# The router product of a mixture-of-experts layer on four column quarters of TensorE

## The chip, the core and the metric

The kernel runs on one core of one Trainium2 chip. The metric is the time of one execution on the device in microseconds, as the median of several runs; profiles are of one execution each.

## What is computed

The reference is one layer of an encoder over 2048 tokens of 1024 channels: a mixer block (spatial gating, a long convolution and cross-attention) and then a mixture of 16 experts in which each expert chooses its 256 tokens. The change lies in the router of the experts, the first line below:

```python
def expert_choice_moe(h, w_router, w1, w3, w2):
    B, L, D = h.shape
    cap = EC_CAPACITY * L // N_EXPERTS
    aff = jax.nn.softmax((h @ w_router).astype(jnp.float32), axis=-1)
    gates, idx = lax.top_k(jnp.swapaxes(aff, 1, 2), cap)
    ...

    x = x + merged @ w_out[l]
    h = rms_norm(x, norm2_g[l])
    x = x + expert_choice_moe(h, w_router[l], w1[l], w3[l], w2[l])
```

Here h has 2048 rows of 1024, and w_router is 1024 by 16. All of it is float32.

## The kernel before

The program is written out engine by engine; each engine runs its own list of instructions in the order of the code and waits on counting semaphores. Its stages follow one another: a set-up (filter network, first norm and transposes), the projections of the mixer, the convolution, the merge with its output projection, the router, the choice of tokens, and the 16 experts.

The router stage works on 4 groups of 4 tiles, a tile being 128 tokens. The rows come in order of time as follows.

- VectorE scales the rows of a group with their norm (`rows`, line 2136, into the eight buffers `h2_t`). GpSimd's queue stores each tile to memory (line 800), and a buffer is written again only when its store has landed. SyncE's queue loads the unscaled rows ahead.
- TensorE transposes each tile in 8 pieces of 128x128 (line 1223) into two PSUM banks. ScalarE copies one bank to SBUF (line 1587), VectorE the other (line 2165), so that `h2_turned` holds a group with channels on partitions: 8 slices of 128 channels by 512 tokens.
- The router product (line 1231) of group g - 1 stands on TensorE behind the transposes of the first tile of group g. It is 8 products, one for each slice of 128 channels, each with 16 columns of weights and 512 tokens, which add up in the first 16 partitions of one PSUM bank, `aux[0]`. A float32 product is executed as two passes, and the profile counts passes.
- ScalarE copies the logits to SBUF (line 1596), after the copy of the third tile of group g. TensorE turns them by four transposes, one for each tile (line 1238), into `aux[1]`, where tokens lie on partitions and experts along the row. VectorE takes the maximum and subtracts it (lines 2145, 2146), ScalarE takes the exponential (line 1601), VectorE divides by the sum (`share`).
- Beside this ScalarE squares the rows of the group after (line 1574), two tiles behind the copy of the first tile and two behind that of the second, then takes the root (line 1578).

The loop of TensorE in `tensor_router` sets the order around the change: for each tile n of group g its transposes, then, at n = 0, the product of the group before, and, at n = 2, the turn of its logits. `w_router` is one of nine constants that GpSimd's queue loads at the start (`CONSTS`, line 649); TensorE waits once for all nine. Elsewhere, in the convolution, the kernel has products that use part of the array: lines 1269 and 1270 contract 64 partitions each, the lower and the upper half, into different banks, and line 1276 writes two products of 64 columns to the lower and the upper 64 partitions of one bank.

Of the kernel before, what the change touches and what calls it, by code (L numbers as in the profile page):

```python
# [23 lines left out]
ACT = mybir.ActivationFunctionType  # L24
# [3 lines left out]
P = 128  # L28
D, SEQ, MEM = 1024, 2048, 256
KT = D // P  # L30
# [30 lines left out]
E, CAP, FF = 16, 256, 1024  # L61
# [76 lines left out]
FREE2 = len(setup_order()) - 1 + 24 * NCH  # L138
FREE3 = FREE2 + 32 + 96 + 16
AUX3 = 12 * NCH + 64 + 16  # L140
ROUTER_MS = SEQ // P + 2
LAST_MS = ROUTER_MS + NCH

# [12 lines left out]
def layout(nc):  # L156

    b = Names()
# [23 lines left out]
    after_bias, at[0] = at[0], g2_at  # L182
    b.g2_row = put("g2_row", [D])
    assert at[0] == after_bias
    b.w_router = put("w_router", [KT, E])
    b.halo = put("halo", [12, 2])
    b.small = put("small", [128])
    phase = at[0]
# [444 lines left out]
def pool_program(nc, pool, b, s, d, t, out):  # L633
# [9 lines left out]
    pool.memset(b.ones, 1.0).then_inc(s.zeros_ready, 1)  # L643
    pool.wait_ge(s.zeros_ready, 3)
    pool.memset(b.halo, 0.0).then_inc(s.zeros_ready, 1)
    tables = [b.ident, b.w_spatial, b.w_router, b.w4, b.dft_h, b.g1_row, b.mg_row, b.bs_row, b.hy_bias]
    for name, buffer in zip(CONSTS, tables, strict=True):
        src = t["c_" + name]
        pool.dma_start(buffer[0:src.shape[0]], src).then_inc(s.consts_loaded, 16)
# [21 lines left out]
    for n in range(19):  # L671
        if n + 4 < 18:
            load_x(n + 4)
        if n >= 2 and n % 2 == 0 and n <= 16:

            g = n // 2 - 1
# [534 lines left out]
def tensor_router(pe, b, s):  # L1211

    for g in range(NCH + 1):
        for n in range(TT):
            tile = g * TT + n
            if g < NCH:
                pe.wait_ge(s.h2_ready, tile + 1)
                if tile >= 2:
                    pe.wait_ge(s.turned2_act, tile - 1)
                    pe.wait_ge(s.turned2_dve, tile - 1)  # L1220
                for h in range(2):
                    for k in range(4):
                        mm = pe.transpose(b.main[2 * (n % 2) + h][:, k * P:(k + 1) * P], b.h2_t[:, tile % RT, (4 * h + k) * P:(4 * h + k + 1) * P], b.ident)
                    mm.then_inc(s.turned2_full, 1)
            if n == 0 and g:
                pe.wait_ge(s.turned2_act, g * TT)
                pe.wait_ge(s.turned2_dve, g * TT)
                if g > 1:
                    pe.wait_ge(s.logits_copied, g - 1)
                for k in range(KT):  # L1230
                    mm = pe.matmul(b.aux[0][0:E], b.w_router[:, k, :], b.h2_turned[:, (g - 1) % 2, k, :], start=k == 0, stop=k == KT - 1)  # L1231
                mm.then_inc(s.logits_full, 1)
            if n == 2 and g:
                pe.wait_ge(s.logits_copied, g)
                if g > 1:
                    pe.wait_ge(s.shifted_ready, g - 1)
                for t in range(TT):
                    mm = pe.transpose(b.aux[1][:, t * E:(t + 1) * E], b.logits[0:E, (g - 1) % 2, t * P:(t + 1) * P], b.ident[0:E, 0:E])
                mm.then_inc(s.logits_turned, 1)


# [326 lines left out]
def scalar_router(act, b, s):  # L1568

    def square(tile):  # L1570
        act.wait_ge(s.rows_in[tile % RT], 16 * (tile // RT + 1))
        if tile:
            act.wait_ge(s.r_ssq, tile)
        act.activation(b.x2_square, b.x2_in[tile % RT], ACT.Square, accum_out=b.r_stat[:, 0, tile:tile + 1]).then_inc(s.r_ssq, 1)

    def root(g):
        act.wait_ge(s.ms_ready, ROUTER_MS + g + 1)
        act.activation(b.r_stat[:, 2, g * TT:(g + 1) * TT], b.r_stat[:, 1, g * TT:(g + 1) * TT], ACT.Sqrt).then_inc(s.sqrt_done, 1)

    for g in range(NCH + 1):  # L1580
        for n in range(TT):
            tile = g * TT + n
            if g < NCH:
                act.wait_ge(s.turned2_full, 2 * tile + 1)
                if n == 0 and g > 1:
                    act.wait_ge(s.logits_full, g - 1)
                act.activation(b.h2_turned[:, g % 2, 0:4, n * P:(n + 1) * P], b.main[2 * (n % 2)].rearrange("p (k c) -> p k c", k=4), ACT.Copy
                               ).then_inc(s.turned2_act, 1)
            if g < NCH - 1 and n < 2:
                square((g + 1) * TT + 2 * n)  # L1590
                square((g + 1) * TT + 2 * n + 1)
            if g < NCH - 1 and n == 1:
                root(g + 1)
            if n == 2 and g:
                act.wait_ge(s.logits_full, g)
                act.activation(b.logits[0:E, (g - 1) % 2], b.aux[0][0:E], ACT.Copy).then_inc(s.logits_copied, 1)
            if n == 3 and g:
                act.wait_ge(s.shifted_ready, g)
                if g > 2:
                    act.wait_ge(s.aff_ready, g - 2)  # L1600
                act.activation(b.expo[:, (g - 1) % 2], b.shifted[:, (g - 1) % 2], ACT.Exp).then_inc(s.expo_ready, 1)
# [679 lines left out]
def inputs_of(x, mem, norm1_g, w_in, gate_b, sgu_ln_g, sgu_ln_b, sgu_w, sgu_b, hy_conv_w, hy_conv_b, hy_f_w1, hy_f_b1,  # L2281
              hy_f_w2, hy_f_b2, hy_f_w3, hy_f_b3, hy_f_w4, hy_f_freq, hy_bias, mem_norm_g, w_kv, w_branch, w_out,
              norm2_g, w_router, w1, w3, w2, final_g):

    c = constants()
    r = {"x": x[0], "mem": mem[0]}
    cols_of = lambda v: v.reshape(-1, P).T
    twice = lambda v: np.concatenate([v, v])[:, None]
    r["c_cols"] = np.concatenate([
        cols_of(sgu_ln_g[0]), cols_of(sgu_ln_b[0]), cols_of(gate_b[0]), *(cols_of(hy_conv_w[0, k]) for k in range(3)),  # L2290
        cols_of(hy_conv_b[0]), twice(hy_f_b1[0]), twice(hy_f_b2[0]), twice(hy_f_b3[0]), twice(hy_f_freq[0])], axis=1)
    diag = np.zeros((3, P, P), np.float32)
    diag[0, 0:33, 0:64] = diag[0, 33:66, 64:128] = hy_f_w1[0]
    diag[1, 0:64, 0:64] = diag[1, 64:128, 64:128] = hy_f_w2[0]
    diag[2, 0:64, 0:64] = diag[2, 64:128, 64:128] = hy_f_w3[0]
    r["c_mlp_w"] = diag.transpose(1, 0, 2)
    r["c_w4"] = np.concatenate([hy_f_w4[0][:, :HYW], hy_f_w4[0][:, HYW:]])
    r["c_w_spatial"] = sgu_w[0].transpose(2, 0, 1)
    r["c_bs_row"] = np.broadcast_to(sgu_b[0][None], (P, GRP, P))
    r["c_hy_bias"] = hy_bias  # L2300
    r["c_w_router"] = w_router[0].reshape(KT, P, E).transpose(1, 0, 2)
    r["c_g1_row"] = np.broadcast_to(norm1_g, (P, D))
    r["c_mg_row"] = np.broadcast_to(mem_norm_g, (P, D))
    for k in ("ident", "feat", "dft_h"):
        r["c_" + k] = c[k]
    for k in ("decay", "fft_tables", "dft_last"):
        r[k] = c[k]
    w = w_in[0]
    st = lambda at: stationary(w[:, at:at + P])[None]
    r["wkv_blocks"] = np.concatenate([stationary(w_kv[0][:, h * P:(h + 1) * P])[None] for h in range(4)] + [moving(w_kv[0][:, 512:])])  # L2310
    start = {"q": 2560, "x1": 1536, "v": 2048, "gate_u": 0, "x0": 1024}
    r["p1_blocks"] = np.concatenate([moving(w[:, 512:1024]) if name == "gate_v" else st(start[name] + j * P) for name, j in P1_STEPS])
    blocks = []
    for p in range(4):
        for n in range(3):
            blocks += [st(3072 + n * D + (2 * p + g) * P)[0] for g in range(2)]
            wb = w_branch[0, n][:, 2 * p * P:(2 * p + 2) * P]
            blocks.append(wb.reshape(4, P, 2, P).transpose(1, 2, 0, 3).reshape(P, BLK))
    r["p3_blocks"] = np.concatenate([np.stack(blocks), moving(w_out[0])])
    moe = np.empty((E * MOE_BLOCKS, P, BLK), np.float32)  # L2320
    for e in range(E):
        at = e * MOE_BLOCKS
        for n, w in enumerate((w1, w3)):
            moe[at + n:at + 16:2] = w[0, e].reshape(KT, P, 8, P).transpose(2, 1, 0, 3).reshape(8, P, BLK)
        moe[at + 16:at + 24] = moving(w2[0, e])
    r["moe_blocks"] = moe
    r["gf_row"] = np.broadcast_to(final_g[None], (P, D))
    f = np.float32
    r["t_iota"] = np.broadcast_to(np.arange(CAP, dtype=f)[None], (P, CAP))
    r["t_ones"] = np.ones((P, P), f)  # L2330
    r["t_lower"] = np.triu(np.ones((P, P), f), 1)
    r["t_same"] = np.kron(np.eye(E, dtype=f), np.ones((8, 8), f))
    r["t_bits"] = np.broadcast_to(np.array([1, 2, 3], f) * f(2.0 ** (BITS - 2)), (P, 3))
    r["t_ids"] = np.stack(np.broadcast_arrays(np.arange(TILES, dtype=f)[None], np.arange(P, dtype=f)[:, None]), axis=2)
    r["p3_next"] = np.stack([r["p3_blocks"][:4]] * 3 + [moe[:4]])
    r["g2_row"] = np.broadcast_to(norm2_g, (P, D))
    return {k: np.ascontiguousarray(v) for k, v in r.items()}
# [15 lines left out]
```

## Time and profile before

| | |
|---|---|
| median of 3 runs | 3427.06 us (3424.40 to 3430.41) |
| the profiled execution | 3427.2 us, of it 3425.5 us span |
| mean granted clock of TensorE | 0.962 |
| TensorE busy | 3115.0 us, 91% of the span |
| VectorE, ScalarE busy | 1844.5 us, 1351.0 us |
| line 1231, router product | 64 passes, in four bursts of 16 |
| line 1238, turn of the logits | 16 passes, in four turns of 4 |

The span is what the profiler saw between the first and the last instruction; the execution's own time is a little longer. A granted clock of 1.0 is 2.4 GHz and one of 0.5 is 1.2 GHz; a value between is a mean over a stretch with both. In a row of the trace, PE is TensorE's matmul, PEld its weight load, DVE is VectorE, ACT is ScalarE, POOL is GpSimd. What stands in brackets behind a row is the idle time of the engine before it and what ended it.

### The profile page before, as it was taken

The numbers are of one execution on the slowest core, as the hardware profiler recorded it, in microseconds if no ns is written. First come the engines' busy times: TensorE is split into PE (matmuls) and PEld (weight loads), VectorE is DVE, ScalarE is ACT, GpSimd is POOL, SyncE is SP. The second block draws the span as 40 slices with busy tenths as digits, with TensorE's granted clock in tenths as the row PEclk, the third lists the DMA queues.
The fourth block names the chain that finished last, engine by engine and source line by source line (L and its number), as shares of the span: only waits on it lengthen the run. The fifth ranks groups of instructions, "written<-read, shape, count | busy, mean of one in ns | idle before, by whom it ended". The sixth has DMA issues, their size and how long they took to land.

```text
span 3425.5 us, 47740 instructions
## 1 busy us (share of the span) xinstructions
PE 3115.0 (91%) x16859; PEld 2530.7 (74%) x16860; DVE 1844.5 (54%) x2588; ACT 1351.0 (39%) x1930; POOL 284.9 (8%) x400
## 2 busy tenths in 40 slices
PE   5889999999477899999999998569999999999997
PEld 2577777777222688788888886269999999999996
DVE  7555656565133335334334335466666666666774
ACT  3633333333343323223323224224454444444654
POOL 2100000000001100000001001000010000001021
PEclk9999999999698899999999999779999999999998
DMA  5933333334696634434425326336666666767895
GB/s 186 368 106 107 119 104 117 112 109 130 185 278 238 219 99 132 164 94 159 142 93 177 125 92 218 136 109 202 202 206 212 214 198 202 212 208 247 294 303 183
DMA packets 163662, 599.55 MB, mean 175 GB/s; under 512 B 19007, under 2 KB 19647, under 8 KB 158703
## 3 DMA queue, kind: packets, MB, share of 16 engines
q1 hardware_dynamic: 115968, 406.29, 36.5%
q0 software_dynamic: 47568, 191.59, 17.1%
q8 instruction: 79, 1.29, 0.1%
q14 instruction: 47, 0.38, 0.0%
HBM read 495.04 MB, written 104.86 MB: 175 GB/s over the span
## 4 chain that ended last, share of the span: by engine, by line
PE 77%; DVE 9%; DMA 6%; issue 4%; ACT 3%; POOL 0%; POOLq 0%; SPq 0%; DVEq 0%; ACTq 0%
PE psum L916 23%; PE psum L918 23%; PE psum L917 23%; DMA fft_in<-a_u_scratch 2%; PE psum L1269 1%; PE psum L1231 1%; PE psum L957 1%; ACT w_hi L1306 1%; PE psum L1113 1%; DMA piece<-br_scratch 1%; DMA acc_scratch<-y_late,idx_late 1%; DVE xs L1715 1%; DMA acc_scratch<-y_t,idx_late 1%; PE psum L951 1%; DVE small L1813 1%
## 5 line engine op out<-in xcount | busy, mean ns | idle before, releaser
L1651 DVE TENSOR_TENSOR w_lo<-w_raw,w_hi 128x1024 fp32r<-128x1024 f32 x664 | 812.2, 1224 | 750.6 <-ACT w_hi L1306 733.2
L1306 ACT ACTIVATE w_hi<-w_raw 128x1024 fp32r<-128x1024 f32 x664 | 698.3, 1053 | 372.6 <-PE psum L918 348.1
L916 PE MATMUL psum<-xin_lo,w_hi 128*128 128x256 f32 x2048 | 582.4, 284 | 8.1 <-DVE w_lo L1651 6.5
L918 PE MATMUL psum<-xin_hi,w_lo 128*128 128x256 f32 x2048 | 581.5, 284 | 0.0
L916 PE MATMUL psum<-h_lo,w_hi 128*128 128x512 f32 x1408 | 562.4, 399 | 20.5 <-DVE w_lo L1651 6.2
L917 PE MATMUL psum<-xin_hi,w_hi 128*128 128x256 f32 x2048 | 579.2, 283 | 0.0
L917 PE MATMUL psum<-h_hi,w_hi 128*128 128x512 f32 x1408 | 558.6, 397 | 0.0
L918 PE MATMUL psum<-h_hi,w_lo 128*128 128x512 f32 x1408 | 558.2, 396 | 0.0
L916 PEld LDWEIGHTS psum<-xin_lo,w_hi 128*128 128x128 f32 x2048 | 388.8, 190 | 9.4 <-DVE w_lo L1651 6.7
L917 PEld LDWEIGHTS psum<-xin_hi,w_hi 128*128 128x128 f32 x2048 | 388.7, 190 | 0.6
L918 PEld LDWEIGHTS psum<-xin_hi,w_lo 128*128 128x128 f32 x2048 | 387.7, 189 | 0.0
L916 PEld LDWEIGHTS psum<-h_lo,w_hi 128*128 128x128 f32 x1408 | 266.2, 189 | 85.4 <-DVE w_lo L1651 6.6
L918 PEld LDWEIGHTS psum<-h_hi,w_lo 128*128 128x128 f32 x1408 | 265.7, 189 | 64.8
L917 PEld LDWEIGHTS psum<-h_hi,w_hi 128*128 128x128 f32 x1408 | 266.0, 189 | 61.3
L1540 ACT ACTIVATE sig<-psum,cols 128x512 f32<-128x512 f32 x96 | 66.1, 689 | 384.6 <-PE psum L918 384.6
L916 PE MATMUL psum<-w_lo,hid_hi 128*128 128x512 f32 x512 | 207.0, 404 | 0.0
L918 PE MATMUL psum<-w_hi,hid_lo 128*128 128x512 f32 x512 | 202.3, 395 | 0.0
L917 PE MATMUL psum<-w_hi,hid_hi 128*128 128x512 f32 x512 | 201.9, 394 | 0.0
L916 PE MATMUL psum<-br_lo,w_hi 128*128 128x512 f32 x384 | 152.6, 397 | 10.4 <-DVE br_lo L2198 10.4
L917 PE MATMUL psum<-br_hi,w_hi 128*128 128x512 f32 x384 | 152.4, 397 | 0.0
L918 PE MATMUL psum<-br_hi,w_lo 128*128 128x512 f32 x384 | 152.2, 396 | 0.0
L2185 DVE TENSOR_TENSOR fft_y<-psum,fft_h 128x512 f32<-128x512 f32 x64 | 44.3, 692 | 145.2 <-ACT fft_h L1610 143.8
(346 smaller groups left out, 4150.3 us busy)
## 6 DMA issues: line engine op xcount, KB each, us to landing
w_raw<-in_moe_blocks_dram SPq DMA_DIRECT2D x380, 512.0 KB, 4.1
w_raw<-in_p_blocks_dram SPq DMA_DIRECT2D x260, 512.0 KB, 3.5
piece<-br_scratch POOLq DMA_DIRECT2D x30, 512.0 KB, 6.0
hT_scratch<-h_stage POOLq DMA_DIRECT2D x5, 2048.0 KB, 13.1
piece<-hT_scratch POOLq DMA_DIRECT2D x20, 512.0 KB, 8.8
a_h_scratch<-ah_stage POOLq DMA_DIRECT2D x8, 1024.0 KB, 7.4
h_raw<-hT_scratch POOLq DMA_DIRECT2D x16, 512.0 KB, 6.6
a_u_scratch<-au_stage POOLq DMA_DIRECT2D x8, 1024.0 KB, 9.6
```

Of the source, the lines that this page charges most:

```text
L916: pe.matmul(o, a[0], c[1], start=first, stop=False)
L917: pe.matmul(o, a[0], c[0], start=False, stop=False)
L918: return pe.matmul(o, a[1], c[0], start=False, stop=last)
L951: mm = pe.transpose(m[:, k * P:(k + 1) * P], b.xs[:, (n - 1) % 2, (4 * h + k) * P:(4 * h + k + 1) * P], ident)
L957: pe.matmul(m, b.dft_h, b.kt[:, t2 % 2, :], start=True, stop=True).then_inc(s.main_full, 1)
L1113: mm = pe.transpose(b.turned[:, k * P:(k + 1) * P], b.gathered[:, h, (4 * half + k) * P:(4 * half + k + 1) * P], b.ident)
L1231: mm = pe.matmul(b.aux[0][0:E], b.w_router[:, k, :], b.h2_turned[:, (g - 1) % 2, k, :], start=k == 0, stop=k == KT - 1)
L1269: pe.matmul(next_aux(), b.fft_c[0:F1, q, j % 4, 0:P], b.fft_in[0:F1, q, j % 4, :], start=True, stop=True).then_inc(s.aux_full, 1)
L1306: act.activation(b.whi[slot], b.raw[slot], ACT.Copy).then_inc(s.hi_ready, 1)
L1540: act.activation(b.sig[:, aux.n % 4, :], b.main[main.n % 4], ACT.Sigmoid, bias=b.cols[:, col:col + 1]).then_inc(s.main_free, 1)
L1651: dve.tensor_tensor(b.wlo[slot], b.raw[slot], b.whi[slot].bitcast(F32), ALU.subtract).then_inc(s.w_ready, 1)
L2185: dve.tensor_tensor(b.fft_y[:, j % Y_RING, :], b.aux[(aux.n - 1) % 2], b.fft_h[:, j % 2, :], ALU.mult).then_inc(s.aux_free, 1)
```

## The change

The weights of the router are padded from 16 to 32 columns with zeros. Product k writes to the quarter k mod 4 of the 128 partitions of `aux[0]`: slices 0 and 4 to partitions 0 to 31, 1 and 5 to 32 to 63, and so on, so that each quarter holds a partial sum over two slices, in its first 16 partitions; the other 16 are zero. ScalarE copies all 128 partitions. The four transposes become four matmuls with a constant of 128 by 16, four unit matrices above each other, which turn the logits and add the four partial sums in one step. That constant is loaded behind the weights, in one transfer with them: 272 columns in place of 128. The order of the instructions on every engine is the same as before, row for row, with other shapes at these two places of TensorE, at ScalarE's copy and at the load.

```diff
--- before.py
+++ after.py
@@ -138,6 +138,7 @@
 FREE2 = len(setup_order()) - 1 + 24 * NCH
 FREE3 = FREE2 + 32 + 96 + 16
 AUX3 = 12 * NCH + 64 + 16
+QUARTER = P // 4
 ROUTER_MS = SEQ // P + 2
 LAST_MS = ROUTER_MS + NCH
 
@@ -182,7 +183,9 @@
     after_bias, at[0] = at[0], g2_at
     b.g2_row = put("g2_row", [D])
     assert at[0] == after_bias
-    b.w_router = put("w_router", [KT, E])
+    b.router = put("router", [KT * QUARTER + E])
+    b.w_router = b.router[:, 0:KT * QUARTER].rearrange("p (k e) -> p k e", k=KT)
+    b.quarters = b.router[:, KT * QUARTER:]
     b.halo = put("halo", [12, 2])
     b.small = put("small", [128])
     phase = at[0]
@@ -643,7 +646,7 @@
     pool.memset(b.ones, 1.0).then_inc(s.zeros_ready, 1)
     pool.wait_ge(s.zeros_ready, 3)
     pool.memset(b.halo, 0.0).then_inc(s.zeros_ready, 1)
-    tables = [b.ident, b.w_spatial, b.w_router, b.w4, b.dft_h, b.g1_row, b.mg_row, b.bs_row, b.hy_bias]
+    tables = [b.ident, b.w_spatial, b.router, b.w4, b.dft_h, b.g1_row, b.mg_row, b.bs_row, b.hy_bias]
     for name, buffer in zip(CONSTS, tables, strict=True):
         src = t["c_" + name]
         pool.dma_start(buffer[0:src.shape[0]], src).then_inc(s.consts_loaded, 16)
@@ -1228,14 +1231,15 @@
                 if g > 1:
                     pe.wait_ge(s.logits_copied, g - 1)
                 for k in range(KT):
-                    mm = pe.matmul(b.aux[0][0:E], b.w_router[:, k, :], b.h2_turned[:, (g - 1) % 2, k, :], start=k == 0, stop=k == KT - 1)
+                    c = k % 4 * QUARTER
+                    mm = pe.matmul(b.aux[0][c:c + QUARTER], b.w_router[:, k, :], b.h2_turned[:, (g - 1) % 2, k, :], start=k < 4, stop=k >= 4)
                 mm.then_inc(s.logits_full, 1)
             if n == 2 and g:
                 pe.wait_ge(s.logits_copied, g)
                 if g > 1:
                     pe.wait_ge(s.shifted_ready, g - 1)
                 for t in range(TT):
-                    mm = pe.transpose(b.aux[1][:, t * E:(t + 1) * E], b.logits[0:E, (g - 1) % 2, t * P:(t + 1) * P], b.ident[0:E, 0:E])
+                    mm = pe.matmul(b.aux[1][:, t * E:(t + 1) * E], b.logits[:, (g - 1) % 2, t * P:(t + 1) * P], b.quarters, start=True, stop=True)
                 mm.then_inc(s.logits_turned, 1)
 
 
@@ -1593,7 +1597,7 @@
                 root(g + 1)
             if n == 2 and g:
                 act.wait_ge(s.logits_full, g)
-                act.activation(b.logits[0:E, (g - 1) % 2], b.aux[0][0:E], ACT.Copy).then_inc(s.logits_copied, 1)
+                act.activation(b.logits[:, (g - 1) % 2], b.aux[0], ACT.Copy).then_inc(s.logits_copied, 1)
             if n == 3 and g:
                 act.wait_ge(s.shifted_ready, g)
                 if g > 2:
@@ -2298,7 +2302,10 @@
     r["c_w_spatial"] = sgu_w[0].transpose(2, 0, 1)
     r["c_bs_row"] = np.broadcast_to(sgu_b[0][None], (P, GRP, P))
     r["c_hy_bias"] = hy_bias
-    r["c_w_router"] = w_router[0].reshape(KT, P, E).transpose(1, 0, 2)
+    wide = np.zeros((P, KT, QUARTER), np.float32)
+    wide[:, :, 0:E] = w_router[0].reshape(KT, P, E).transpose(1, 0, 2)
+    quarters = np.tile(np.eye(QUARTER, E, dtype=np.float32), (4, 1))
+    r["c_w_router"] = np.concatenate([wide.reshape(P, KT * QUARTER), quarters], axis=1)
     r["c_g1_row"] = np.broadcast_to(norm1_g, (P, D))
     r["c_mg_row"] = np.broadcast_to(mem_norm_g, (P, D))
     for k in ("ident", "feat", "dft_h"):
```

## Rows read from the trace of the kernel before

**Rows 1.** The page, chain that ended last: share of the span by line

```profile
PE psum L916 23%; PE psum L918 23%; PE psum L917 23%; DMA fft_in<-a_u_scratch 2%; PE psum L1269 1%; PE psum L1231 1%; PE psum L957 1%; ACT w_hi L1306 1%; PE psum L1113 1%; DMA piece<-br_scratch 1%; DMA acc_scratch<-y_late,idx_late 1%; DVE xs L1715 1%; DMA acc_scratch<-y_t,idx_late 1%; PE psum L951 1%; DVE small L1813 1%
```

**Rows 2.** The chain in order of time, router stage: start us, us, what

```profile
2137.02 1.17 PE psum L1223 x8
2138.19 8.54 PE psum L1231 x16
2146.73 0.60 PE psum L1223 x4
...
2147.85 1.15 ACT x_square L1574 x2
...
2151.68 0.60 PE psum L1238 x4
...
2155.03 1.30 DVE h_t L2136
2156.37 1.97 PE psum L1223 x8
2158.34 8.71 PE psum L1231 x16
...
2179.73 8.25 PE psum L1231 x16
...
2190.60 0.41 PE psum L1238 x4
...
2192.87 7.04 PE psum L1231 x16
```

**Rows 3.** Busy time by stretch, bursts one and four; PEclk is the granted clock

```profile
2138.20:2146.70 8.50, 8.50 (x17) 1.60 (x17) 2.96 (x3) 2.30 (x5) 4.20 (x8) 0.82 0.87 301
2192.90:2199.90 7.00, 7.00 (x16) 1.42 (x16) 0.45 (x2) 0.00 (x0) 0.00 (x0) 1.00 0.00 0
```

**Rows 4.** Timeline of weight loads in burst two: start us, us, instruction

```profile
2159.10 0.15 PEld L1231 LDWEIGHTS psum<-h_turned,w_router 128*16 128x16 f32 x1 [0.70 <-issue]
2159.95 0.15 PEld L1231 LDWEIGHTS psum<-h_turned,w_router 128*16 128x16 f32 x1 [0.70 <-issue]
...
2162.59 0.10 PEld L1231 LDWEIGHTS psum<-h_turned,w_router 128*16 128x16 f32 x1 [0.33 <-issue]
2163.02 0.10 PEld L1231 LDWEIGHTS psum<-h_turned,w_router 128*16 128x16 f32 x1 [0.33 <-issue]
```

**Rows 5.** Timeline of the convolution's halves and next products, two windows

```profile
1011.62 0.65 PE L1276 MATMUL psum<-fft_y,fft_c 128*64 128x512 f32 x2
...
1012.10 0.60 PE L1276 MATMUL psum<-fft_y,fft_c 128*64 128x512 f32 x2
1012.63 0.69 PE L1269 MATMUL psum<-fft_in,fft_c 64*128 64x512 f32 x1
1012.64 0.69 PE L1270 MATMUL psum<-fft_in,fft_c 64*128 64x512 f32 x1
1013.17 0.59 PE L1269 MATMUL psum<-fft_in,fft_c 64*128 64x512 f32 x1
```

**Rows 6.** Line 1238, the turn: duration ns min/median/max, first and last start

```profile
L1238 PE MATMUL psum<-ident,logits x16: 207/246/284, 2151.7 to 2200.8; 16*128 16x16 f32 x16
```

**Rows 7.** Lines 1596 and 1587, ScalarE's copies from PSUM

```profile
L1596 ACT ACTIVATE logits<-psum x4: 570/570/587, 2151.1 to 2199.9; 16x512 f32<-16x512 f32 x4
...
L1587 ACT ACTIVATE h_turned<-psum x16: 578/597/599, 2128.5 to 2191.6; 128x512 f32<-128x512 f32 x16
```

**Rows 8.** Line 1231, the router product's passes

```profile
L1231 PE MATMUL psum<-h_turned,w_router x64: 589/592/1061, 2138.1 to 2199.3; 128*16 128x512 f32 x64
```

**Rows 9.** Timeline from 59 to 60 us, TensorE behind the wait for constants

```profile
59.45 1.23 PE L945 MATMUL psum<-w,k 128*128 128x512 f32 x1 [11.89 <-DVE k L1691]
```

**Rows 10.** Line 800, stores of rows, 2139 to 2141.6 us

```profile
L800 POOL DMA_DIRECT2D h_scratch<-h_t x4: 531/534/537, 2139.9 to 2141.5; - x4
...
DMA to landing us min/median/max: 7.0/9.7/11.2
```

## Prediction

> **What bounds the kernel now.** I read the page's chain of waits by line first, then that chain through the router stage in order of time, then the granted clock of the four stretches that the change touches, then single instructions. The router product at line 1231 carries 1% of the whole chain [rows 1]; the change touches nothing else on the chain but this line and what stands around it in the router stage. There the reader is to see four bursts of 16 TensorE passes, 8.54, 8.71, 8.25 and 7.04 us, all on the chain, 32.54 us together [rows 2]. A float32 product of this kernel is two passes, so 8 products are 16. Between bursts the chain goes through the transposes of the next tile, squares on ScalarE, the copy of the logits, their turn at line 1238, and the scaling of the next rows on VectorE [rows 2]. No burst is hidden: each is released by the copy of its group's last tile, and the next group's copies and squares, which stand behind it in the order of TensorE and ScalarE, wait for it.
>
> The granted clock is a mean of 0.82 in the first burst and 1.00 in the fourth [rows 3]. Inside the second burst the weight loads of successive passes stand 0.85 us apart at the start (1.2 GHz) and 0.43 us apart some 4 us later (2.4 GHz) [rows 4]. Ahead of the first three bursts TensorE had idled and then only transposed; ahead of the fourth it had worked nearly without a pause.
>
> **The product on column quarters.** The change keeps 8 products and 16 passes per burst, each with 32 columns of weights in place of 16, but spreads them over four column quarters, two products each. What they cost hangs on whether quarters work side by side. The trace has the case with two: in the convolution, line 1276 writes two column halves of one bank, each a 128x64 product over 512 columns. The first passes of both halves stand at 1011.62 us, the second passes of both at 1012.10, and the next work of TensorE at 1012.63 us [rows 5]. That is 1.01 us for four passes, which at 0.43 us would be 1.72 us if they went singly. So halves overlap fully. Four at once the trace doesn't show. The ends for four passes, one of each quarter, are one pass (0.43 or 0.85 us, all side by side) and four passes (none). I take one pass, since the nearest row, with two, shows no loss at all.
>
> A burst is then 4 passes one after another: 4 x 0.85 + 0.05 for the first weight load (the first step of the halves took 0.48 us, 0.05 more than 0.43 [rows 4, 5]), 3.45 us at 1.2 GHz, or 1.77 us at 2.4 GHz. Each burst would still begin at the level at which it begins now, and at the lower one its 3.45 us are over about when the clock now rises. I take three at 1.2 GHz and one at 2.4 GHz: 3 x 3.45 + 1.77 = 12.12 us. **Term one: 12.12 - 32.54 = -20.4 us.** All at 1.2 GHz gives -18.7, all at 2.4 GHz -25.5.
>
> **The turn of the logits.** Four transposes of 16 partitions become four float32 products over 128 partitions, so 8 passes in place of 4. At 1.2 GHz the four took 0.60 us, at 2.4 GHz 0.41 us [rows 2], and there are two turns at either level. One of these matmuls takes 284 ns at most and 207 ns at least [rows 6], so the other three add (0.60 - 0.28) / 3 = 0.11 us or (0.41 - 0.21) / 3 = 0.07 us each. Four more: 0.43 or 0.27 us. **Term two: 2 x 0.43 + 2 x 0.27 = +1.4 us**, all on the path, since the maximum on VectorE waits for it. From above it is bounded by 8 transposes of full tiles, 1.97 and 1.17 us [rows 2]: 2 x (1.97 - 0.60) + 2 x (1.17 - 0.41) = +4.3 us. From below by 0: more passes of no smaller operands can't be a gain.
>
> **The copy of the logits** on ScalarE covers 128 partitions in place of 16. With 16 it takes 570 ns, and the copy of 128x512 from the same memory at line 1587 takes 597 ns [rows 7]: +0.1 us for four, between 0 and that.
>
> **The clock of what follows a burst.** A shorter burst may leave the clock at its lower level. On the chain 4 transposes stand behind bursts one and two each (0.60 us, so at 2.4 GHz) and 12 behind burst three, one more tile and a half of the next. Eight take 1.17 us at 2.4 and 1.97 at 1.2 GHz [rows 2], 0.10 us more for each one; 20 of them 2.0 us, and the last two turns 0.2 us more each: +2.4 us at most, 0 at least. I take **+0.8 us**, about a third of it: the burst begins as now, and TensorE goes on from it into these transposes without a pause, as now.
>
> **Changing between the whole array and quarters** happens eight times. The nearest row is the step from line 1276 to line 1269: the two steps of 0.48 us that begin at 1011.62 end at 1012.58, and the next work starts at 1012.63 [rows 5], so 0.05 us. **+0.4 us**, between 0 and 8 x 0.16 = 1.3 us (0.16 is the tail of one pass, 0.59 - 0.43 [rows 4, 8]). The Trainium skill, TensorEngine Tiling (Array Packing), Key Properties, says that a change of tiling mode drains the engine. By it the upper end would hold, and the forecast would be 0.9 us higher; the row above speaks for less.
>
> **At no cost.** The larger constant (272 columns instead of 128) comes in by a load of GpSimd's queue at the start. The first work of TensorE behind the wait for all constants that the chain holds begins at 59.45 us, and VectorE releases it, not a load [rows 9]; if that cover were gone, the 74 KB more would cost about 1.0 us at the pace of a store of 512 KB that lands after 7.0 us [rows 10]. All buffers behind it move by 576 bytes, which moves no instruction. No step changes its place on any queue, and no DMA is added.
>
> **What is late next.** When burst one ends 5 us sooner, the rows of the third group on VectorE are wanted about 4.5 us sooner, at 2150.5 instead of 2155.03 us [rows 2]. They overwrite buffers whose stores must have landed: four issued from 2139.9 to 2141.5 us, which land after 7.0 to 11.2 us [rows 10], so from 2146.9 to 2152.7 us. The first row, which the chain needs, has 3.6 us to spare; the fourth, at 2154.1, about 1.4 us. With bursts at 2.4 GHz the later rows would touch that limit and wait some tenths, off the path. ScalarE's first two squares of a group lie beside the burst, 1.15 us each by the two behind it that stand on the chain [rows 2]; a burst of 3.45 us still covers them, and one of 1.77 us is followed by transposes that do. Behind the router stage stands the choice of tokens, which waits for its result, so the gain is kept to the end.
>
> **Sum.** -20.4 + 1.4 + 0.1 + 0.8 + 0.4 = -17.7 us. The profiled execution took 3427.2 us (span 3425.5), within 0.2 us of the median of the runs, 3427.06. So 3409.5 us. With all terms at their favourable ends 3427.2 - 25.5 = 3401.7; at their unfavourable ends -18.7 + 4.3 + 0.1 + 2.4 + 1.3 = -10.6, 3416.6 us.
>
> **Rivals.**
> 1. Strict order. If the second pass of one quarter had to begin before the first pass of the next, only the second pass of a product could overlap with the first pass of the following one, and a burst would be 9 steps: 4 x 0.85 + 5 x 0.43 = 5.6 us three times and 9 x 0.43 = 3.9 us once, 20.6 us. That is -11.9 + 2.4 = -9.5, 3417.7 us (2.4 is the sum of the costs with 0.5 for the clock, which a longer burst lifts sooner). Against it: line 1270's first pass begins 0.01 us after line 1269's first pass and 0.53 us before line 1269's second [rows 5], though the program has both passes of 1269 first. The Trainium skill, TensorE: Matmul & The Clock Gate, Part 3, The mechanism, says that matmuls start and end strictly in the order of the program; this rival is what that rule would make of the burst, and the trace does not agree with it, with the 0.53 us just named. Chance 0.10.
> 2. Four streams share a limit that two don't reach, and go two by two: 8 steps, 4 x 0.85 + 4 x 0.43 = 5.1 us three times and 3.4 once, 18.7 us, -13.8 + 2.4 = -11.4, 3415.8 us. Nothing in the trace shows four streams; with two no loss is seen. Chance 0.14.
> 3. The change doesn't do what it says: quarters go singly at today's steps. Then only the costs remain, +1.4 + 0.1 + 0.4 = +1.9, 3429.1 us. The halves speak against it. Chance 0.07.
> 4. Slower: quarters go singly, and every change of quarter lays bare the tail of a pass and a weight load. There are 8 products in a burst, 32 in all; a tail is 0.16 to 0.21 us (0.59 - 0.43 and 1.06 - 0.85) [rows 4, 8], a load 0.10 to 0.15 us [rows 4], about 0.3 us together: 32 x 0.3 + 1.9 = +11.5, 3438.7 us. It decides from (6.9 - 1.9) / 32 = 0.16 us a change on. Today's 16 columns on one place hide both. Chance 0.04.
>
> **How the numbers follow.** My forecast has 0.65. 0.2% is 6.9 us, about what a measurement of this kernel can tell from no change. The forecast and rivals 1 and 2 are faster by more: 0.89. Rival 3 is within it, 0.07, and rival 4 beyond, 0.04. For the range I leave out rivals 3 and 4 (0.11) and take in rivals 1 and 2, from 3402 (all at 2.4 GHz) to 3418.5 us.
>
> **What would show it.** Right: line 1231's passes start in fours within some 0.02 us, bursts of 1.8 to 3.5 us on the chain, the turn 0.7 to 1.1 us, and the stretches between bursts about as long as now. Passes that start in twos speak for rivals 1 or 2, which the order of first and second passes tells apart; passes 0.43 us apart throughout for rival 3, and with gaps for rival 4. The forecast is wrong in its clock term if bursts or transposes show another level than I took, and in its cover if VectorE waits for the stores of the rows.

## The result and the profile after

The kernel before took 3428.32 us and the changed kernel 3350.26 us (medians of four runs each, side by side); the ratio is 0.9778, 95% interval 0.976 to 0.9796. That is 78 us less, where 17.7 were forecast, and outside the range. The profiled execution of the changed kernel took 3358.08 us with a span of 3356.4 us, the longest of its four runs (the others 3348.62 to 3350.92), so its trace shows 69 of the 78 us.

From the first work of TensorE in each stage to that of the next, in us (the merge is counted from the last transpose of the convolution, line 1291, some 3 us before its own first pass; the experts from their first to their last dense pass). "Move alone" and "change without move" are the first two experiments below.

| stage | before | after | difference | move alone | change without move |
|---|---|---|---|---|---|
| up to the first dense pass | 154.9 | 152.7 | -2.2 | 153.7 | 154.4 |
| projections and attention | 703.9 | 699.6 | -4.3 | 699.7 | 704.3 |
| convolution | 249.3 | 247.4 | -1.9 | 247.4 | 250.8 |
| merge | 1019.2 | 999.0 | -20.2 | 995.5 | 1019.8 |
| router | 75.9 | 58.2 | **-17.6** | 74.7 | 58.2 |
| choice of tokens | 62.7 | 63.1 | +0.4 | 62.5 | 63.2 |
| experts | 1142.0 | 1118.8 | **-23.2** | 1116.8 | 1143.3 |

The router stage lost what was forecast for the whole kernel. The other 51 of the 69 us come from stages in which no instruction changed. (In the changed kernel lines 1231, 1238, 1596, 1223 and 916 to 918 are 1235, 1242, 1600, 1226 and 919 to 921. The dense products at the last three hold each operand split into two parts, `hi` and `lo`, which the rows of ScalarE and VectorE name fp32r, and make three passes of them: lo by hi, hi by hi, hi by lo.)

**The router stage.** The chain in order of time, after (start us, us, what), which answers to [rows 2]:

```profile
2110.26 2.43 PE psum L1235 x16
2112.69 0.61 PE psum L1226 x4
...
2117.66 1.39 PE psum L1242 x8
...
2124.99 3.57 PE psum L1235 x16
2128.57 0.60 PE psum L1226 x4
...
2134.61 1.28 PE psum L1242 x8
...
2141.83 3.57 PE psum L1235 x16
2145.40 1.56 PE psum L1226 x12
...
2148.12 1.06 PE psum L1242 x8
...
2150.93 1.96 PE psum L1235 x16
2152.91 0.61 ACT logits L1600
2153.52 0.04 issue
2153.56 1.08 PE psum L1242 x8
```

The four bursts are 2.43, 3.57, 3.57 and 1.96 us, 11.53 together where 12.12 were forecast. Lines 1235 and 1242 by line (minimum, median and maximum in ns, first and last start), which answer to [rows 8] and [rows 6]:

```profile
L1235 PE MATMUL psum<-h_turned,router x64: 590/1061/1063, 2110.2 to 2152.3; 128*32 128x512 f32 x64
L1242 PE MATMUL psum<-router,logits x32: 262/263/377, 2117.7 to 2154.4; 128*128 128x16 f32 x32
```

A single pass is as long as before; passes now lie side by side. The timeline of TensorE in the second and the fourth burst, each line what starts within a short window:

```profile
2124.92 1.08 PE L1235 MATMUL psum<-h_turned,router 128*32 128x512 f32 x4
...
2150.93 0.64 PE L1235 MATMUL psum<-h_turned,router 128*32 128x512 f32 x4 [0.83 <-ACT h_turned L1591]
```

Four passes of 1.06 us end 1.08 us after the first began, so they start within 0.02 us: one of each quarter. The next four start 0.85 us later in the second burst and 0.43 us later in the fourth. The clock by stretch (busy us and count by engine, then PEclk, DMA share, GB/s), for bursts two and four:

```profile
2125.00:2128.50 3.50, 3.50 (x17) 0.53 (x17) 2.69 (x6) 1.96 (x4) 1.06 (x2) 0.50 1.04 411
2150.90:2152.90 2.00, 1.93 (x16) 0.50 (x16) 0.50 (x3) 0.00 (x0) 0.00 (x0) 1.00 0.00 0
```

Burst two went wholly at 0.50 (1.2 GHz), burst four at 1.00 (2.4 GHz).

**The rest of the kernel.** The same view over 800 us of the merge and 700 us of the experts; first before, then after:

```profile
1200.00:2000.00 800.00, 797.80 (x3424) 642.54 (x3423) 331.63 (x355) 247.80 (x284) 41.87 (x78) 1.00 0.40 130
2500.00:3200.00 700.00, 700.00 (x5208) 654.79 (x5207) 459.68 (x557) 346.52 (x465) 55.77 (x40) 1.00 0.69 214
```

```profile
1200.00:2000.00 800.00, 795.78 (x3502) 658.00 (x3501) 337.26 (x362) 251.90 (x289) 41.85 (x78) 1.00 0.40 132
2500.00:3200.00 700.00, 700.00 (x5372) 657.54 (x5371) 481.57 (x584) 368.96 (x503) 68.09 (x49) 1.00 0.72 231
```

This is where the time went. In both kernels TensorE is hardly ever short of work there and the granted clock is 1.00, but in the same 800 us it starts 3502 passes instead of 3424, and in the 700 us 5372 instead of 5208. Each pass follows sooner on the one before it: TensorE's first number in a window says busy, the count says at what pace. On the page the costliest groups show it too (busy us, mean ns of one, idle before), before and then after:

```profile
L916 PE MATMUL psum<-xin_lo,w_hi 128*128 128x256 f32 x2048 | 582.4, 284 | 8.1 <-DVE w_lo L1651 6.5
L916 PE MATMUL psum<-h_lo,w_hi 128*128 128x512 f32 x1408 | 562.4, 399 | 20.5 <-DVE w_lo L1651 6.2
```

```profile
L919 PE MATMUL psum<-xin_lo,w_hi 128*128 128x256 f32 x2048 | 573.4, 280 | 15.2 <-DVE w_lo L1655 13.6
L919 PE MATMUL psum<-h_lo,w_hi 128*128 128x512 f32 x1408 | 555.1, 394 | 23.1 <-DVE w_lo L1655 6.8
```

Five ns a pass look like nothing beside a group's 284 or 399 ns, but the groups at lines 916 to 918 hold some 14,600 passes and carry 69% of the chain [rows 1].

### The profile page after: what moved, and what is told of

Read it like the earlier page. It is cut to its first block, busy times and chain, and to the rows that moved or that the text cites. A ratio compares the mean times of both kernels' runs of the same rounds, so it can differ in the third digit from the quotient of the medians.

```text
span 3356.4 us, 47772 instructions
## 1 busy us (share of the span) xinstructions
PE 3031.2 (90%) x16875; PEld 2505.8 (75%) x16876; DVE 1841.5 (55%) x2588; ACT 1348.5 (40%) x1930; POOL 293.4 (9%) x400
## 4 chain that ended last, share of the span: by engine, by line
PE 75%; DVE 9%; DMA 7%; issue 4%; ACT 3%; POOL 0%; SPq 0%; POOLq 0%; ACTq 0%; DVEq 0%
PE psum L919 23%; PE psum L921 23%; PE psum L920 23%; DMA fft_in<-a_u_scratch 2%; ACT w_hi L1310 1%; PE psum L960 1%; DMA acc_scratch<-y_late,idx_late 1%; PE psum L1273 1%; PE psum L1116 1%; DMA piece<-br_scratch 1%; DVE xs L1719 1%; DMA acc_scratch<-y_t,idx_late 1%; DVE small L1817 1%; ACT prob L1426 1%; PE psum L954 1%
## 5 line engine op out<-in xcount | busy, mean ns | idle before, releaser
L1655 DVE TENSOR_TENSOR w_lo<-w_raw,w_hi 128x1024 fp32r<-128x1024 f32 x664 | 811.7, 1223 | 739.7 <-ACT w_hi L1310 722.5
L919 PE MATMUL psum<-xin_lo,w_hi 128*128 128x256 f32 x2048 | 573.4, 280 | 15.2 <-DVE w_lo L1655 13.6
L919 PE MATMUL psum<-h_lo,w_hi 128*128 128x512 f32 x1408 | 555.1, 394 | 23.1 <-DVE w_lo L1655 6.8
L920 PE MATMUL psum<-xin_hi,w_hi 128*128 128x256 f32 x2048 | 571.6, 279 | 0.0
L921 PE MATMUL psum<-xin_hi,w_lo 128*128 128x256 f32 x2048 | 571.5, 279 | 0.0
L920 PE MATMUL psum<-h_hi,w_hi 128*128 128x512 f32 x1408 | 551.3, 392 | 0.0
L921 PE MATMUL psum<-h_hi,w_lo 128*128 128x512 f32 x1408 | 550.6, 391 | 0.0
L919 PE MATMUL psum<-br_lo,w_hi 128*128 128x512 f32 x384 | 150.1, 391 | 11.9 <-DVE br_lo L2202 11.9
```

The lines of the kernel that those rows point to most:

```text
L919: pe.matmul(o, a[0], c[1], start=first, stop=False)
L920: pe.matmul(o, a[0], c[0], start=False, stop=False)
L921: return pe.matmul(o, a[1], c[0], start=False, stop=last)
L1655: dve.tensor_tensor(b.wlo[slot], b.raw[slot], b.whi[slot].bitcast(F32), ALU.subtract).then_inc(s.w_ready, 1)
```

## The experiments

The change does two things: it computes the router product on quarters, and, because the constant grows from 512 to 1088 bytes in each partition, it moves every buffer placed behind it by 576 bytes. The weight blocks `w_hi` and `w_lo` lie ahead of it and stay. The pace of a pass is given below as the mean step in the trace from the start of one dense pass to the start of the next, with steps over 260 ns left out as waits.

**1. The move alone** (the kernel before with a gap):

```diff
     b.w_router = put("w_router", [KT, E])
+    at[0] += 576
     b.halo = put("halo", [12, 2])
```

> The kernel before with 576 unused bytes behind the router's weights, so that every buffer behind them stands where the change puts it; no instruction differs. Theory A (the move of the buffers against the weight blocks sets the pace of TensorE's passes): steps of passes with 512 columns 233 to 227 ns in the merge, 120 to 116 ns with 256 columns in the experts, 3428 - 51 = about 3377 us. Theory B (the position of the activations by itself, their alignment, does it): the same 3377 us. Theory C (something else of the change, not the move, makes the passes faster): 3428 us, steps of 233 ns.

Measured: 3370.21 us, ratio 0.983 (0.981 to 0.9849), some 7 us less than theories A and B expected, and far from C. Its window over 1200 to 2000 us has the changed kernel's pace, and its router stage the old 74.7 us:

```profile
1200.00:2000.00 800.00, 795.89 (x3509) 658.10 (x3508) 339.25 (x364) 252.17 (x289) 41.86 (x78) 1.00 0.41 132
```

**2. The change without the move** (the constant placed behind all other buffers, its old 512 bytes left free):

```diff
-    b.w_router = put("w_router", [KT, E])
+    hole, at[0] = at[0] + 512, 228224
+    b.router = put("router", [KT * QUARTER + E])
+    at[0] = hole
```

> The change, with its larger router constant in free space at the end of the memory and the old 512 bytes left empty, so that no other buffer moves. Theories A and B: only the router stage gets shorter, 75.9 to 58.2 us, 3428 - 18 = about 3410 us, steps of 233 ns in the merge. Theory C: 3350 us.

Measured: 3409.97 us, ratio 0.9941 (0.9924 to 0.9957), against a forecast of 3409.5 for the change as it was read. Its window is that of before:

```profile
1200.00:2000.00 800.00, 798.39 (x3431) 645.05 (x3430) 332.84 (x357) 248.14 (x285) 41.86 (x78) 1.00 0.40 130
```

The two parts, -57.5 and -17.7 us against the 3427.66 us of before in that comparison, add up to -75.1; together they gave -78, and each ratio's interval is some 6 us wide to either side. The quarters and the move are two separate gains.

**3. Everything moved by 576 bytes, weight blocks too**, which changes each buffer's own address as the first run did, and no distance between buffers:

```diff
-    base, end = 16512, 229344
+    base, end = 16512 + 576, 229344
```

> The kernel before with all buffers moved by 576 bytes, the weight blocks too, so that distances between buffers stay and addresses change. Theory A (distance of the two operands): 3428 us, steps of 233 ns. Theory B (each operand's own address): about 3377 us, steps of 227 ns.

Measured: 3427.44 us, ratio 0.9995 (0.9984 to 1.0005). The window is back at the old pace:

```profile
1200.00:2000.00 800.00, 798.45 (x3431) 644.34 (x3430) 333.13 (x358) 247.69 (x284) 41.84 (x78) 1.00 0.40 130
```

This is what theory A expected. So not the address of a buffer, but its distance from the weight blocks sets the pace.

**4. The weight blocks, and the small buffers up to the router constant, moved by 512 bytes** (that constant goes to the end, so that the buffers behind it stay):

```diff
-    base, end = 16512, 229344
+    base, end = 16512 + 512, 229344
...
+    hole, at[0] = at[0], 228224
     b.w_router = put("w_router", [KT, E])
+    at[0] = hole
```

> The kernel before with the weight blocks, the identity and the columns moved by 512 bytes, and the activations where they were (the router's weights go to free space at the end). Theory A: the pace changes although the activations stay, most likely to 227 ns in the merge and about 3377 us, since the distance of the operands grows from 64 to 576 bytes (modulo 2048); any clear change from 233 ns speaks for it. Theory B with the activations' address: 3428 us and 233 ns.

Measured: 3429.09 us, ratio 1.0002 (0.9991 to 1.0012). Theory A's 227 ns did not come; by itself this run speaks for theory B, which run 3 had already excluded. With run 3 it says that a distance changed by 512 bytes changes nothing: the pace repeats with a period that divides 512. From here on distances are given modulo 512, the activation buffer's start less the weight block's. Before, the projection, merge and branch buffers stood at 448 and the experts' inputs and hidden rows at 384; after, they stand at 0 and 448.

**5. The burst undone, the move kept**: all eight products of a burst go to one quarter (the copy and the turn then cover its 32 partitions).

```diff
-                    c = k % 4 * QUARTER
+                    c = 0
...
```

> The changed kernel with all eight products of a group added up in the first column quarter, 32 columns of weights as in the change, the copy and the turn over those 32 partitions. If quarters side by side are what shortens the router stage: bursts of 16 steps again, 8.5 us and 7.0 us, router stage 58.2 + 20 = about 78 us, 3350 + 20 = about 3370 us. If the wider weights or the other copy and turn did it: 58 us and 3350 us.

Measured: 3379.67 us, ratio 0.9857 (0.9822 to 0.9892), from two runs, where about 3370 were expected; the router stage takes 80.7 us, 22.4 more than the changed kernel's. Its chain:

```profile
2107.46 7.76 PE psum L1235 x16
...
2128.11 7.67 PE psum L1235 x16
...
2149.75 8.79 PE psum L1235 x16
...
2164.07 8.50 PE psum L1235 x16
```

The bursts are 32.72 us again, 21.2 more than on four quarters, with the same 32-column weights. So their shortening is the quarters' work alone.

**6 to 8. Three sets of distances.** In each, gaps ahead of the buffers of the changed kernel set another distance for each kind of pass; one gap of run 7:

```diff
     b.h_raw = put("h_raw", [4, BLK])
+    at[0] += 192
     b.h_hi = put("h_hi", [KT, CH], F32R)
```

> The changed kernel with unused bytes ahead of six buffers, so that the distance of each from the weight blocks, modulo 512 bytes, is: projections' h 32, merge's h 64, branches 128, merged 32, experts' input 0, hidden 64. So far for passes with 512 columns moving activations: 448 gives 233 ns, 0 gives 227. For 512 columns with activations as weights: 384 gives 233, 448 gives 230, 0 gives 227. For 256 columns: 384 gives 120, 448 gives 116. Theory A1 (the distance modulo 512 alone, with a narrow bad place): 227, 227, 227, 227 ns and 114 to 116 ns for the input. Theory A2 (any distance other than 0 is bad): the first four near 233, 114 for the input. Theory A3 (a period of 128 or 64): branches at 128 as at 0, 227 ns, the 64s as 448, 233 ns.

> As s1, with distances: projections' h 192, merge's h 256, branches 320, merged 384, experts' input 64, hidden 128. A1: 227 ns for the first three unless one lies in the bad place, 233 for merged as 384 gave for hidden before. A2: all near 233, 120 for 256 columns. A3: 192 and 320 as 448, 233 ns; 256 as 0, 227 ns.

> As s1, with distances: projections' h 480, merge's h 384, branches 96, merged 96, experts' input 128, hidden 0. A1: a value between 227 and 233 ns for 480, 227 or 233 for 384 by how wide the bad place is, 227 for the rest. A2: all near 233 but hidden, 227. A3: 384 as 0, 227 ns, and 480 as 96.

Measured: 3402.21 us (ratio 0.9922, 0.9894 to 0.9951), 3383.61 us (0.9868, 0.9839 to 0.9897) and 3407.09 us (0.9931, 0.9901 to 0.9961). All three are slower than the changed kernel. None of the three theories holds. A1's one narrow bad place fell: good distances are the exception, and most are as slow as before's. A2 came closest, but at 64 a pass of 512 columns took 229.1 ns, and the experts' input took 120.7 at 0, where 114 was expected. Of A3, 256 was as fast as 0 (227.7 ns), but 128 was not (232.2).

**9. All buffers 256 bytes further**, from the changed kernel:

```diff
+    at[0] += 256
     b.h_hi = put("h_hi", [KT, CH], F32R)
...
+    at[0] += 256
     b.h3_hi = put("h3_hi", [KT, CH], F32R)
...
+    at[0] += 256
     b.xin_hi = put("xin_hi", [KT, CAP], F32R)
```

> The changed kernel with every split activation buffer of the dense products 256 bytes further from the weight blocks (distances 256 modulo 512 for the mixer, merge and projection buffers, 192 for the expert buffers). Theory A4, the pace repeats every 256 bytes of distance: pace of the changed kernel everywhere (226.7 to 227.7 ns at 512 columns, 116.0 at 256 columns), projections near 700 us, merge near 997, experts near 1118, 3346 to 3358 us. Rival, it repeats only every 512 bytes: the expert passes at 192 go at some 120 ns, experts near 1143, near 3376 us; if the mixer buffers are slow there too, up to 3410.

Measured: 3349.21 us, ratio 0.9774 (0.9758 to 0.9791), the changed kernel's time; window:

```profile
1200.00:2000.00 800.00, 796.20 (x3511) 658.50 (x3510) 339.39 (x364) 251.88 (x290) 41.84 (x78) 1.00 0.40 132
2500.00:3200.00 700.00, 700.00 (x5371) 657.48 (x5371) 482.97 (x589) 367.93 (x501) 67.70 (x49) 1.00 0.72 232
```

The pace repeats every 256 bytes; a half or a quarter of that is no period, as 128 and 64 differ from 0 in run 6.

**10. The kernel before with 64 bytes left free** ahead of the merge's buffers, and nothing else:

```diff
+    at[0] += 64
     b.h3_hi = put("h3_hi", [KT, CH], F32R)
```

> The kernel before with nothing of the change in it: 64 bytes are left free ahead of the merge stage's buffers (h3, branch, merged), so that only these change their distance from the weight blocks, from 448 to 0 modulo 512. Theory A, the pace hangs on the distance of the two buffers that a pass reads: the merge stage alone falls from 1019 to 995 to 999 us, projections stay at 704, convolution at 249, experts at 1142, near 3405 us. Rival, the whole program is moved against something else (code, store times): other stages change too, or the merge stage does not.

Measured: 3405.08 us, ratio 0.9933 (0.9917 to 0.995). The merge takes 999.0 us in place of 1019.2, the projections 703.9 and the experts 1143.8, as before. One line that adds a gap of 64 bytes gives 23 us, more than the quarters do, and the gain appears only in the passes that read the moved buffers:

```profile
1200.00:2000.00 800.00, 795.80 (x3501) 657.88 (x3500) 338.62 (x364) 252.07 (x289) 41.86 (x78) 1.00 0.40 132
2500.00:3200.00 700.00, 700.00 (x5208) 654.77 (x5207) 463.50 (x559) 352.75 (x474) 56.00 (x41) 1.00 0.69 217
```

**11 and 12. Other places for the experts' buffers**, from the changed kernel, with gaps ahead of `xin_hi` and `hid_hi` (32 and 32 bytes, then 384 and 448):

> The changed kernel with the expert inputs at distance 480 and the hidden rows at 0 modulo 512 instead of 448 and 448, everything ahead of them where the change has it. If 448 is a single good place for 256 columns: 120 ns a pass, experts near 1143, near 3376 us. If the good place is broad on that side: 116 ns, experts near 1118, near 3350 us.

> The changed kernel with the expert inputs at distance 320 and the hidden rows at 256 modulo 512. If the pace repeats every 256 bytes: inputs as at 64, 118.5 ns (some 6,126 steps, so 15 us over the changed kernel), hidden rows 229.0 ns, experts near 1133, near 3365 us. If it does not: up to 120.7 ns and 3378 us, or back at 116 ns and 3350.

Measured: 3370.34 us (ratio 0.9832, 0.9816 to 0.9849) and 3365.57 us (0.9818, 0.9802 to 0.9835). The inputs' passes went at 119.1 and 118.6 ns; experts 1134.7 and 1131.3 us. At 320 they were within 0.1 ns of the 118.5 of distance 64, which the period of 256 asks for; 480 lay between the two cases that were written down.

**All distances together.** Mean step in ns, by the distance of the operand that streams from the operand that is loaded as weights, modulo 256 (so the sign turns round where the weight block streams). The 96 passes on `mem` with 256 columns are left out: their means lie between 129 and 146 ns at the same distance:

| distance | 512 columns, block loaded | 512 columns, block streams | 256 columns, block loaded |
|---|---|---|---|
| 0 | 226.7 to 227.7 | 226.7 to 229.0 | 120.7 |
| 32 | 233.2 | 233.3 | |
| 64 | 229.1 to 229.7 | 228.9 to 231.1 | 118.5, 118.6 |
| 96 | 233.5 | | |
| 128 | 232.2 to 233.1 | 232.7 to 233.3 | 120.2 to 120.4 |
| 160 | | 234.3 | |
| 192 | 233.3 | 233.2 | 115.8, 116.0 |
| 224 | 233.3 | 233.3 | 119.1 |

By this table the changed kernel's places (0 for 512 columns with the block loaded, 192 for 256 columns) are the best ones measured; nothing tried was faster by more than runs differ.

**No other engine is needed.** VectorE, ScalarE and the DMA work beside these passes on the same blocks, so they might be what a pass collides with. The kept traces answer that. In the merge there are steps (passes on `h` and `br`) with no instruction of VectorE, ScalarE or GpSimd and no DMA packet from 0.2 us before to 0.2 us behind them: 167 before, with a mean of 233.6 ns, and 171 after, with 226.7. The pace is that of all steps, so it is TensorE's own two operands that set it. The kernel before points the same way inside one stage: the buffer `h` of the projections gives 233.3 ns where the block is loaded and 229.0 where it streams.

## Why the prediction was wrong, step by step

**The step that failed** stands under "At no cost": "All buffers behind it move by 576 bytes, which moves no instruction." It moves none, and it changed the pace of TensorE. The move was priced at 0 and is worth -57.5 us (run 1). No rival held it, so the range could not either.

The size follows from the table. In the merge 2304 + 1152 passes of 512 columns with the block loaded gain 6.6 ns (233.3 to 226.7), 22.8 us, and 768 with the block streaming 3.4 ns (230.1 to 226.7), 2.6 us: 25.4 in all. The stage lost 20.2 us in the changed kernel's profile and 23.7 in that of run 1; in the former TensorE's waits in the stage grew by 4.1 us (11.9 instead of 10.4 for `br_lo`, 6.8 instead of 6.2 for `w_lo`, 4.2 instead of 2.2 without a releaser). In the experts 6144 passes gain 4.3 ns (120.3 to 116.0) and 1536 gain 3.2 ns (232.7 to 229.5): 31.3 us, of which the stage shows 23.2. Some of the rest is a wait, which the timeline of the changed kernel shows near the end of the experts (in brackets the idle time before the pass and its releaser):

```profile
3300.84 0.58 PE L919 MATMUL psum<-xin_lo,w_hi 128*128 128x256 f32 x1 [12.76 <-DVE w_lo L1655]
```

Before, the same kind of wait was 6.5 us. That fits passes which use up the stock of split weights sooner, so that VectorE's splits are late next; it accounts for 6.3 of the 8.1 us. In the projections 1920 passes gain 5.7 ns, 10.9 us, and the stage lost 4.3; TensorE waits there longer for the softmax (for ScalarE's `prob` 21.2 us instead of 18.8, for `pt_lo` 13.5 instead of 12.4), which is 3.5 of the missing 6.6 us; where the rest went stays open.

The Trainium skill, SBUF — State Buffer, "SBUF: two separate sides", says that TensorE, ScalarE and VectorE's own port pair never wait for anyone at the memory; and the Trainium skill, TensorE: Matmul & The Clock Gate, Part 2, Step-by-step, says that TensorE has two independent read ports, one for what streams and one for the weights. Read together they would make the place of a buffer free, as the prediction had it. The first is not contradicted here, as the slow pace needs no other engine. That the two reads have no effect on each other does not agree with the counts: 3424 passes before against 3501 in the same 800 us, with only a distance changed (run 10).

**The quarters.** Term one (-20.4) measured 11.53 - 32.54 = -21.0 us. The step it rested on, one pass as the length of four, holds: fours start within 0.02 us, and run 5 brings the bursts back. Three bursts were taken at 1.2 GHz and one at 2.4; bursts two and three were (3.57 against 3.45 us forecast), burst four too (1.96 against 1.77), but in burst one the clock rose on the way, and it took 2.43 us. That the sum came within 0.6 us is in part luck: in the other runs with quarters the clock mostly rose at other places (in run 11 burst four went at 1.2 GHz), and the four bursts took 10.3 to 12.3 us together. Rivals 1 and 2 asked for 9 or 8 steps in a burst; there are 4. A quarter alone takes a pass every 0.43 or 0.85 us (run 5), so four that start together are the first passes of four products, which no second pass held back. The Trainium skill, TensorE: Matmul & The Clock Gate, Part 3, The mechanism, says that matmuls start strictly in the order of the program. Taken pass by pass, with the second pass of a product ahead of the next product's first, this does not agree with the trace: the second start of burst two would come 0.85 us after the first, and all four lie within 0.02 us. Taken product by product it is not contradicted, and the trace doesn't tell the passes of a product apart. The Trainium skill's up to 4x for a dimension of at most 32 (TensorEngine Tiling (Array Packing), Theoretical Speedup) agrees: 7.04 us became 1.96, 3.6 times less.

**The turn** was mis-sized: 1.39 + 1.28 + 1.06 + 1.08 = 4.81 us against 2.04 before ([rows 2], with 0.60 and 0.43 for the two turns not shown), +2.8 where +1.4 was taken. The step from one of the eight passes to the next is 0.11 us at 2.4 GHz ((1.06 - 0.26) / 7), not 0.07, so the row for eight transposes of full tiles (1.17 us), named as the upper bound, was the nearer one. That each pass now loads all 128 partitions of the logits is not the reason: in run 5 it loads 32, and the turns at 2.4 GHz take the same 1.06 and 1.07 us (1.89 and 1.88 at the lower clock). Why a pass of this product takes longer than one of a transpose stays open.

**The small terms.** Copy, clock and change of mode were to cost 1.3 us. What is left of the stage after bursts and turns is -17.6 + 21.0 - 2.8 = +0.6 us for all three, less than the stage differs by from run to run (74.6 to 76.2 us in the five runs with the old router). The clock term is about nothing in this trace: after a burst the four transposes take 0.61 and 0.60 us and the twelve 1.56 (1.48 in run 5, where the long burst stands ahead of them). In runs 2, 7 and 11 the four transposes behind one burst took 0.2 to 0.3 us more than here, so it isn't always nothing. The Trainium skill, TensorEngine Tiling (Array Packing), Key Properties, says that a change of mode drains the engine. A cost that the quarters add by it does not show: behind burst one, both times at 2.4 GHz where it ends, the next transpose starts 0.53 us after the last pass did, before as after. The three errors, -0.6, +1.4 and -0.7, cancel to +0.1, so it is luck that the router stage came out at -17.6 and run 2 at -17.7.

**Rivals 3 and 4** (no overlap, or a cost at each change of quarter) are disproved by the fours and by run 5.

## What to carry to other kernels

A change of a buffer's size is also a change of every later buffer's place: test it alone, with a bare gap in the old kernel, before the whole gain or loss is put down to the instructions that changed. Where TensorE is busy without a pause and the clock is at 1.00, the count of passes in a fixed window is what shows a change of pace; the busy share cannot. The window must hold the same mix of shapes: in the experts' 700 us run 1 counts 5328 and the changed kernel 5372 at the same steps, so the mean step of each shape is the surer measure. In a kernel bound by such passes it may pay to try a few distances between the streamed and the loaded operand, for each shape apart.

## What the runs showed of the hardware

The pace of the float32 passes read from split buffers (type fp32r) hangs on the distance between the two operands in a partition, with a period of 256 bytes: 226.7 against 233.3 ns at 512 columns (2.8%), 116.0 against 120.3 to 120.7 at 256 columns (3.6%). The good places differ by shape: 0 is the best for 512 columns and the worst measured for 256. Seen as what streams less what is loaded, the pattern at 512 columns is the same whichever of the two is the weight block, and in the merge the two paces are there with every other engine idle. The granted clock was 1.00 in the windows of the merge and the experts, and a shift of everything together changes nothing. Why two reads should meet in this way no run here shows; that they meet at the memory is only an inference from the dependence on distance. Distances were tried in steps of 32 bytes, and not all of them. Nor was it tried whether plain float32 products, as those of the router, have such places.
